# A transformer block and two further layers on one core: the identity is multiplied by itself in PE's waits at the stages' transitions

### Which function is being tuned?

```python
h = h + rms_norm(mix @ w_out, g_mix_post)                    # mix: attention and pooling of rms_norm(h) @ w_in
hn = rms_norm(h, g_ffn_pre)
h = h + rms_norm((silu(hn @ w_gate) * (hn @ w_up)) @ w_down, g_ffn_post)
h = h + sigmoid(h @ w_ple_gate) * rms_norm(p @ w_ple_proj, g_ple)
for l in range(2):
    proj = rms_norm_2(h, pre_norm[l]) @ w_in[l]              # layer 1 also rms_norm_2(h, kv_norm) @ w_kv
    y = concat(branch[l](proj) * silu(gate), memory_attention(proj, mem) * silu(g_mem)) @ w_out[l]
    h = h + rms_norm_2(y, post_norm[l])
```

### What was edited?

A new step, `Busy`, waits until its step's bank of PSUM is free and multiplies the identity by three copies of itself, 128 x 384 in float32, `n` times into that bank. The product or norm that comes next in the bank begins with `start=True` and overwrites it. `Busy` is put ahead of such steps, with counts from 2 to 18; a count of zero leaves the wait for the bank alone.

```diff
+        self.steady = self.ident.unsqueeze(1).broadcast_to((P, 3, P))
+class Busy(Step):
+    def __init__(self, k, st, n):
+        super().__init__(k)
+        self.st, self.n = st, n
+    def pe(self, pe):
+        k = self.k
+        k.bank_free(pe, self.st.bank)
+        for _ in range(self.n):
+            pe.matmul(k.ps[:, self.st.bank, 0:3 * P], k.ident, k.steady, start=True, stop=True)
 # mixer
+    weave(main, (0, [Busy(k, main[0], 3)]), ...
+    weave(vprods, (0, [Busy(k, vprods[0], 3)]), ...
+    weave(kv_prods, (2, [Busy(k, kv_prods[2], 4)]), ...
+    chain(..., second, [...] + [(4, [Busy(k, second[4], 6)]), (6, [Busy(k, second[6], 5)])], steady=(0, 5))
 # chain: steady=(0, 0) unless given
+    weave(second, ..., (7, [Busy(k, rows[0], steady[0]), rows[0], rs[0]]))
+    k.late = [..., (4, chains[1][8:] + [Busy(k, rows[1], steady[1]), rows[1], rs[1]])]
 # feed_forward
+        steady = [(2, [Busy(k, prods[2], 6)]), (3, [Busy(k, prods[3], 6)])]
+        weave(prods, *(steady + late if p == 0 else [(2, down)]))
+    weave(emb[0][:6], (0, [Busy(k, emb[0][0], 8)]), (2, [Busy(k, norms[0], 11), norms[0]]), ...
+    weave(emb[1][:6], ..., (2, [Busy(k, norms[1], 11), norms[1]] + splits[0][2:4]), ...
 # finish_layer
+    weave(first, (0, [Busy(k, first[0], (14, 18)[layer])]), ...
+        chain(k, ev, y, acc, second, back=..., steady=(10, 2))
 # layer_b (second: the first step of the last ST token products)
+    weave(main, ..., (2, [Busy(k, main[2], 6)]), (3, [Busy(k, main[3], 3)]), *late,
+          (main.index(second), [Busy(k, second, 8)]), ...
```

More of the change, by code:

```diff
@@ L2976, in mixer @@
     load_mem = [Dma(k, mem_rows[j], A["mem_2"].rearrange("b m d -> (b m) d")[toks[j], :], f"dma_x{j}") for j in range(2)]
-    yield from weave(main, (1, [turned[4]]), (2, [turned[5], split[4], Constants(k)]), (3, [turned[6], split[5]]), (4, [split[6], turned[7], split[7]]),
+    yield from weave(main, (0, [Busy(k, main[0], 3)]), (1, [turned[4]]), (2, [turned[5], split[4], Constants(k)]), (3, [turned[6], split[5]]), (4, [split[6], turned[7], split[7]]),
                      (4, [After(k, act=used, dve=used, pool=used)]), (9, [After(k, dve=[("made", "all")]), pooling]),
@@ L2994, in mixer @@
     turned = [("turn", st.id) for st in mem]
-    yield from weave(vprods, (2, [mem[0]]), (3, [mem[1], TurnRow(k, mem[0])]), (4, [TurnRow(k, mem[1]), After(k, act=pooled, dve=pooled, pool=pooled)]),
+    yield from weave(vprods, (0, [Busy(k, vprods[0], 3)]), (2, [mem[0]]), (3, [mem[1], TurnRow(k, mem[0])]), (4, [TurnRow(k, mem[1]), After(k, act=pooled, dve=pooled, pool=pooled)]),
                      (5, [SplitRow(k, mem[0])]), (6, [SplitRow(k, mem[1]), After(k, sp=turned, pool=turned), FirstBias(k, bias, att)]))
@@ L3020, in mixer @@
                                [("tokens_act", prods[0].id), ("tokens_dve", prods[1].id)]))
-    yield from weave(kv_prods, (0, [att_sq[0], pool_sq[0]]), (1, [att_r[0], pool_r[0]]), *by(2, splits[0], 2))
+    yield from weave(kv_prods, (2, [Busy(k, kv_prods[2], 4)]), (0, [att_sq[0], pool_sq[0]]), (1, [att_r[0], pool_r[0]]), *by(2, splits[0], 2))
     y = k.at(F, KT, S)
@@ L3032, in mixer @@
                      (4, [turns[0], x_dma[4]]), (5, [turns[1], x_dma[5]]), (6, [turns[2], x_dma[6]]), (7, [turns[3], x_dma[7]]))
-    yield from chain(k, ev, y, acc, second, [(1 + j, [turns[4 + j]]) for j in range(4)])
+    yield from chain(k, ev, y, acc, second, [(1 + j, [turns[4 + j]]) for j in range(4)] + [(4, [Busy(k, second[4], 6)]), (6, [Busy(k, second[6], 5)])], steady=(0, 5))
 class TurnX(Step):
@@ L3064, in dve, with chain @@
         dve.tensor_copy(k.x[:, 4:8, i * P:(i + 1) * P], k.ps[:, self.bank + 1, :].rearrange("p (a b) -> p a b", a=4)).then_inc(*s.xt_dve.up(i))
-def chain(k, ev, y, acc, second, extra=(), back=None):
+def chain(k, ev, y, acc, second, extra=(), back=None, steady=(0, 0)):
     r = k.halves(k.R)
@@ L3078, in chain @@
     there = [[After(k, dve=[back[h]])] if back else [] for h in range(2)]
-    yield from weave(second, *extra, (1, [norms[0]]), (2, there[0]), *by(2, chains[0], 2), (7, [rows[0], rs[0]]))
-    k.late = [(0, [norms[1]] + there[1]), (1, chains[1][:3]), (2, chains[1][3:6]), (3, chains[1][6:8]), (4, chains[1][8:] + [rows[1], rs[1]])]
+    yield from weave(second, *extra, (1, [norms[0]]), (2, there[0]), *by(2, chains[0], 2), (7, [Busy(k, rows[0], steady[0]), rows[0], rs[0]]))
+    k.late = [(0, [norms[1]] + there[1]), (1, chains[1][:3]), (2, chains[1][3:6]), (3, chains[1][6:8]), (4, chains[1][8:] + [Busy(k, rows[1], steady[1]), rows[1], rs[1]])]
 def feed_forward(k):
@@ L3097, in feed_forward @@
         prods = [Product(k, ws[i], x, hidden, i, h) for i, h in order]
-        yield from weave(prods, *(late if p == 0 else [(2, down)]))
+        steady = [(2, [Busy(k, prods[2], 6)]), (3, [Busy(k, prods[3], 6)])]
+        yield from weave(prods, *(steady + late if p == 0 else [(2, down)]))
         wd = [Weights(k, w_down[:, 2 * p + q:2 * p + q + 1, :], 1, D) for q in range(2)]
@@ L3123, in feed_forward @@
     yield from weave(down[:KT], (4, turn[:2]), (6, turn[2:]))
-    yield from weave(emb[0][:6], (2, [norms[0]]), (5, adds[0][0:2]))
+    yield from weave(emb[0][:6], (0, [Busy(k, emb[0][0], 8)]), (2, [Busy(k, norms[0], 11), norms[0]]), (5, adds[0][0:2]))
     yield from weave(down[KT:], (2, adds[0][2:4]), (5, adds[0][4:6]), (7, adds[0][6:8]))
-    yield from weave(emb[1][:6], (0, splits[0][0:2]), (2, [norms[1]] + splits[0][2:4]), (4, adds[1][0:1]), (5, splits[0][4:6]))
+    yield from weave(emb[1][:6], (0, splits[0][0:2]), (2, [Busy(k, norms[1], 11), norms[1]] + splits[0][2:4]), (4, adds[1][0:1]), (5, splits[0][4:6]))
     yield from weave(emb[0][6:] + emb[1][6:], (0, adds[1][1:2]), (1, adds[1][2:3]), (2, [norm_e[0]]), (4, splits[0][6:] + [norm_e[1]] + adds[1][3:]))
@@ L3217, in finish_layer @@
     yield from [norm.end(0, parts[0]), norm.end(0, parts[1]), *one[2:4], norm.end(0, parts[2]), *one[4:6], Prepare(k, one=True), *one[6:]]
-    yield from weave(first, (1, [norm.begin(1, range(4)), *back[:1]]), (2, [norm.end(1, parts[0]), *two[:2]]),
+    yield from weave(first, (0, [Busy(k, first[0], (14, 18)[layer])]), (1, [norm.begin(1, range(4)), *back[:1]]), (2, [norm.end(1, parts[0]), *two[:2]]),
                      (3, [norm.end(1, parts[1]), norm.begin(1, range(4, BT)), *two[2:4]]), (4, [norm.end(1, parts[2]), *two[4:6]]),
@@ L3221, in finish_layer @@
     if layer == 0:
-        yield from chain(k, ev, y, acc, second, back=[st.event() for st in back])
+        yield from chain(k, ev, y, acc, second, back=[st.event() for st in back], steady=(10, 2))
         return
@@ L3253, in layer_b @@
         main += [TokenProduct(k, pieces, x, j, ev, n) for j in range(ST)]
+        second = main[-ST]
     of_v = [("tokens_act", main[-2].id), ("tokens_dve", main[-1].id)]
@@ L3259, in layer_b @@
                              lambda i, iq: k.at(X + (6 + i) * S, S)[:, iq * P:(iq + 1) * P], X + 3072)
-    yield from weave(main, (1, k.keep[:1]), *late, (5, k.keep[1:]), (8, [After(k, dve=kept), fetch]), *slots_at(11, memory.slots()))
+    yield from weave(main, (1, k.keep[:1]), (2, [Busy(k, main[2], 6)]), (3, [Busy(k, main[3], 3)]), *late, (main.index(second), [Busy(k, second, 8)]), (5, k.keep[1:]), (8, [After(k, dve=kept), fetch]), *slots_at(11, memory.slots()))
     strip, lam_at = k.at(F + 16384, S), F + 17408
```

### What did one profiled run look like?

How to read it: one execution, slowest core, us unless ns; L and a number is a source line. 1 busy time by engine, 2 the same in 40 slices (tenths; PEclk the granted TensorE clock), 3 DMA queues, 4 the chain that set the end, 5 groups by cost and what they waited for, 6 DMA issues and landing times.

```text
span 3217.7 us, 49963 instructions
## 1 busy us (share of the span) xinstructions
PE 2847.2 (88%) x20746; PEld 2294.3 (71%) x20746; DVE 1695.8 (53%) x3047; ACT 978.0 (30%) x1832; POOL 676.8 (21%) x531
## 2 busy tenths in 40 slices
PE   7998878699999999869999977887878899999877
PEld 6776667588888888757788846777756678766655
DVE  3425565544444444576455227778745432377744
ACT  3214444311111111454221121222144222145552
POOL 2113233211101011063111102223202211122113
PEclk9998999899999999989999977989889899999988
DMA  3111032011111111113111200000032201111042
GB/s 99 50 54 45 14 100 73 25 59 46 46 49 50 46 53 40 46 53 105 53 34 46 76 21 2 3 29 3 3 99 79 87 32 35 34 40 37 30 127 95
DMA packets 200322, 162.45 MB, mean 50 GB/s; under 512 B 5232, under 2 KB 173850, under 8 KB 199586
## 3 DMA queue, kind: packets, MB, share of 16 engines
q1 hardware_dynamic: 200098, 159.26, 15.9%
HBM read 137.19 MB, written 22.05 MB: 49 GB/s over the span
## 4 chain that ended last, share of the span: by engine, by line
PE 72%; DVE 12%; ACT 6%; issue 5%; POOL 3%; DMA 2%; SPq 0%; DVEq 0%; ACTq 0%; POOLq 0%
PE ps L725 15%; PE ps L727 14%; PE ps L726 14%; PE ps L2291 7%; PE ps L1843 3%; PE ps L1767 2%; PE ps L1469 2%; PE ps L1471 1%; PE ps L1470 1%; ACT r L685 1%; PE ps L1834 1%; PE ps L777 1%; DVE r L690 1%; PE ps L779 1%; PE ps L778 1%
## 5 line engine op out<-in xcount | busy, mean ns | idle before, releaser
L725 PE MATMUL ps<-r,r 128*128 128x512 f32 (+1 forms) x2304 | 938.0, 407 | 96.8 <-DVE r L690 56.0
L726 PE MATMUL ps<-r,r 128*128 128x512 f32 (+1 forms) x2304 | 908.2, 394 | 0.0
L727 PE MATMUL ps<-r,r 128*128 128x512 f32 (+1 forms) x2304 | 907.7, 394 | 0.0
L725 PEld LDWEIGHTS ps<-r,r 128*128 128x128 f32 x2304 | 442.2, 192 | 229.6 <-DVE r L690 64.9
L671 POOL TENSOR_TENSOR sb<-sb 128x1024 f32<-128x1024 f32 x138 | 275.8, 2004 | 1301.8 <-DMA sb<-in_w_ffn_up 483.6
L726 PEld LDWEIGHTS ps<-r,r 128*128 128x128 f32 x2304 | 442.6, 192 | 93.7 <-issue 7.8
L727 PEld LDWEIGHTS ps<-r,r 128*128 128x128 f32 x2304 | 441.0, 191 | 94.0
L690 DVE TENSOR_TENSOR r<-sb,r 128x1024 fp32r<-128x1024 f32 x198 | 268.9, 1365 | 234.4 <-ACT r L685 234.1
L2291 PE MATMUL ps<-sb 64*64 64x64 f32 (+2 forms) x8832 | 298.6, 228 | 81.6 <-issue 47.8
L2291 PEld LDWEIGHTS ps<-sb 64*64 64x64 f32 (+1 forms) x8832 | 283.5, 138 | 106.7 <-issue 81.3
L685 ACT CAST r<-sb 128x1024 fp32r<-128x1024 f32 x198 | 204.9, 1043 | 215.9 <-POOL sb L671 215.8
(11 more groups left out here) (272 smaller groups left out, 3622.9 us busy)
## 6 DMA issues: line engine op xcount, KB each, us to landing
sb<-in_w_out SPq DMA_DIRECT2D x36, 512.0 KB, 4.1
sb<-in_a_w_in SPq DMA_DIRECT2D x29, 512.0 KB, 4.0
sb<-in_w_ffn_gate SPq DMA_DIRECT2D x22, 512.0 KB, 3.8
sb<-in_w_ffn_up SPq DMA_DIRECT2D x22, 512.0 KB, 3.9
sb<-in_w_ffn_down SPq DMA_DIRECT2D x22, 512.0 KB, 3.4
sb<-in_w_in SPq DMA_DIRECT2D x17, 512.0 KB, 4.1
sb<-in_x SPq DMA_DIRECT2D x16, 512.0 KB, 5.5
xs<-sb SPq DMA_DIRECT2D x4, 2048.0 KB, 9.7
```

The lines of the kernel that those rows point to most:

```text
L725: pe.matmul(self.out, w.hi[:, q, self.cols], hi, start=(q == 0), stop=False)
L726: pe.matmul(self.out, w.hi[:, q, self.cols], lo, start=False, stop=False)
L727: ins = pe.matmul(self.out, w.lo[:, q, self.cols], hi, start=False, stop=(q == w.nk - 1))
```

### What were the times without the change?

| | |
|---|---|
| time, median of 3 runs | 3220.7 us (3216.71 to 3222.69) |
| the profiled execution: span | 3217.7 us |
| mean granted TensorE clock, of full speed | 0.942 |
| PE busy with matmuls | 2847.2 us (88%) |
| VectorE, ScalarE, GpSimd busy | 1695.8, 978.0, 676.8 us |
| chain that ended last: PE, VectorE, ScalarE, issue, GpSimd | 72%, 12%, 6%, 5%, 3% |

### Faster or slower?

The edit cost 0.51% of the run time.

The kernel became slower: 3235.3 us (3233.8 to 3242.4), against 3221.1 us for the kernel before in the same series. The ratio is 1.0051, with a 95% interval of 1.0036 to 1.0065, where 0.9942 was forecast.

What follows compares the result with a forecast made beforehand. The prediction took PE's cold restarts after waits for VectorE or ScalarE as the cost to remove: fourteen times 1.7 us is 24 us, less about a quarter swallowed, some 18 us, giving 3202 us, between 3190 and 3215.

Steps and rivals of the forecast that it cites:

- A restart at 1.2 GHz costs PE 1.7 us: Product behind a wait, as at 553.46 us: 8 matmuls start at half clock, costing PE 8 x 0.2 = 1.7 us.
- A call of 384 columns takes 0.64 us: Each filling call on PE: 0.64 us for 384 columns, against about 0.86 us for 512, at full clock.
- The filling starts while the clock is still high and lies inside the wait, in all eighteen places: At PE's filled waits: the clock stays high throughout, and the product behind starts at once at 0.23 us a matmul.
- the waits of about 9 us that eleven calls were to fill: Ahead of L583: eleven calls fill 7.0 us of PE's 9.2 us wait.
- About a quarter of the gain is swallowed by the next wait: Over fourteen places, 24 us of PE time: about a quarter lost to the next wait on another engine.
- the forecast's 18 us: Whole kernel: what is left of fourteen times 1.7 us, 24 us, after about a quarter is swallowed; 0.6% less time.
- The two fillings ahead of the output products are worth little, since ScalarE sets the pace: Behind L1379: operand pieces arrive at ScalarE's pace, so a faster PE only waits longer; counted as worth little.
- The way to the other side, an overrun of 0.5 us in each of eighteen places at half clock, 3230 us: All eighteen places: calls at half clock, 1.28 us each, overrun waits by about 0.5 us; 3230 us; slower had chance 0.06.

### Why was the prediction wrong?

The forecast was 3202 us, 0.6% faster; the kernel took 3235.3 us, 0.5% slower.

**The main cause.** Of the 129 multiplications of the identity (the calls), 42 in five places begin in the course of PE's wait or at its end, or where PE had nothing to wait for, and PE does them while the work behind them could have run. With these five places taken out the kernel took 3220.45 us, 1.0003 of the kernel before (0.9992 to 1.0014); with them it took 1.0051. There are two kinds of them.

- At the first embedding product (8 calls), the long wait of PE was one for a bank of PSUM to be evicted by VectorE. At the second norm of that stage (11 calls) PE waited 9.2 us for sums, and the bank was evicted in the course of that wait, by the traces 3.7 us into it in the changed kernel and 6.9 us into it where these two places alone were filled. The calls wait for the same bank as the step behind them. So at the first place they begin when the wait is over, after 6.5 us of idle time and at a clock that had fallen meanwhile, and PE takes 7.5 us over them; at the second, what is left of the wait is too short for them. The kernel before with these two places alone filled took 3233.3 us, 1.0041 of its time (1.0024 to 1.0057). With the same 19 calls written to banks that had been evicted earlier it took 3219.9 us, 1.0000 (0.9988 to 1.0012). This is shown, by two kernels that differ in the banks alone.
- At the first norm of the embedding (11 calls), the last layer's token products (8) and the memory's third product (4) PE had no wait at all: the calls put off the next matmul by 7.1, 5.2 and 2.3 us. Behind the last layer's token products a wait of 6.6 us came 8.8 us later in the kernel before. With the embedding's three places taken out the ratio was 1.0028 (1.0016 to 1.0040), and with the 8 and the 4 taken out as well 1.0003. The eleven calls of the first norm weren't taken out alone: their 7.1 us are read from the trace, and the kernel before with all three embedding places filled (1.0055, 1.0039 to 1.0071) can't be told from the one without these eleven (1.0041).

How the 15 us divide among the five stays open: the parts don't add up. The calls of one place move what happens at another, as the two figures for the second norm's bank show (3.7 and 6.9 us).

**Step by step.**

- *A restart at 1.2 GHz costs PE 1.7 us: right, and a little low.* Behind the wait that ended at 553.46 us, the calls lay inside the wait, the clock stayed at 1.00, and the product behind ran at 0.23 us a matmul from its second on: from its first matmul to its last 5.4 us passed, where 7.2 us had. At the third product of the feed-forward part it was 2.1 us less. The Trainium skill, page "TensorE: Matmul & The Clock Gate", section "HAM oscillation — how this bites in real kernels", puts the loss at half of the time spent throttled. The trace agrees: the product that began cold in the kernel before spent 3.54 us at a clock of 0.50, and took 1.8 us longer.
- *A call of 384 columns takes 0.64 us: right.* Eleven took 7.09 us at a clock of 1.00, 0.645 us each.
- *The filling starts while the clock is still high and lies inside the wait, in all eighteen places: the step that failed.* It was read from one transition, at 553.46 us, and carried to the others. Three fillings began 3.7 to 6.5 us late, and four began where there was no wait; the waits of about 9 us that eleven calls were to fill lay at the embedding's second norm and behind it, and none at its first. The diff showed both: the call waits for its step's bank first, and a step's place in the list is not where the profile's longest waits lie.
- *About a quarter of the gain is swallowed by the next wait: mis-sized.* Of the forecast's 18 us nothing could be measured. With the 87 calls of the other thirteen places alone the mean clock rose from 0.942 to 0.948, and the time was 1.0003 of the kernel before (0.9992 to 1.0014), so that by the interval at most 0.08% was gained, some 2.6 us. One way in which the gain is lost is seen in the trace of that kernel: in the feed-forward part the product that ran at full clock was done 2.1 us sooner, and the next one waited 2.1 us longer for VectorE, whose two preparations of weights stayed 13.73 us apart. In two other kernels with the same calls at that place they were 11.57 us apart and the next product kept the 2.1 us, so the loss isn't certain at each place, and how the whole gain was lost stays open.
- *The two fillings ahead of the output products are worth little, since ScalarE sets the pace: right.* The one in the recurrent layer began 5.3 us late and put off its product by 6.1 us, and within 12 us the trace had made that up.
- *The way to the other side, an overrun of 0.5 us in each of eighteen places at half clock, 3230 us: near in time, wrong in mechanism.* Of the calls behind a late start, the eight and the fourteen ran at mean clocks of 0.66 and 0.78 and the eleven at 1.00; the three ahead of the program's first product ran at 0.54 and put nothing off. Most places didn't overrun at all.

### What carries over to other kernels?

Before a wait is filled, look at what ends it: a filler that waits for the same semaphore, here the eviction of a PSUM bank, begins when the wait ends, and all of it lies on the path of the work behind it. Check each place in the order of the engine's own program, one at a time, and let the filler write where nothing is pending. And look at the next wait of that engine before you count what the clock gives back: 87 calls that raised the clock gave no time that could be measured.

### What did the runs show of the hardware?

The granted clock fell inside waits of 5 to 7 us (a mean of 0.87 over a wait of 6.50 us, 0.75 over 5.60 us), and work that began after such a wait paid for it even if it was itself meant to keep the clock up: eight calls had a mean of 0.66 and took 7.5 us, where eight at the last layer's token products took 5.15 us at 1.00.

Executions of one program differ where VectorE and GpSimd meet. In the profiled executions of the changed kernel, and of a kernel that has calls at two places behind 1340 us alone, written to free banks, VectorE's rest of a weight block (L690, after the change L705) near 565 us took 2.8 us; in the changed kernel with the calls of two places moved to other banks it took 1.30 us. The three timelines in this order:

```profile
564.54 1.90 POOL L686 TENSOR_TENSOR sb<-sb 128x1024 f32<-128x1024 f32 x1
564.74 2.78 DVE L705 TENSOR_TENSOR r<-sb,r 128x1024 fp32r<-128x1024 f32 x1 [2.15 <-ACT r L700]
```

```profile
564.56 1.90 POOL L686 TENSOR_TENSOR sb<-sb 128x1024 f32<-128x1024 f32 x1
564.74 2.80 DVE L705 TENSOR_TENSOR r<-sb,r 128x1024 fp32r<-128x1024 f32 x1 [2.15 <-ACT r L700]
```

```profile
562.67 1.30 DVE L705 TENSOR_TENSOR r<-sb,r 128x1024 fp32r<-128x1024 f32 x1 [2.15 <-ACT r L700]
562.86 2.88 POOL L686 TENSOR_TENSOR sb<-sb 128x1024 f32<-128x1024 f32 x1
```

Here, whichever of the two began first was quick, and the other took about 1 to 1.5 us longer. The Trainium skill, page "SBUF — State Buffer", section "SBUF: two separate sides", says that a VectorE operation with two inputs in SBUF and a GpSimd operation that reads SBUF take a shared pair of ports in turn, the first for a whole instruction, while the other stands still. The three timelines agree. The second of these kernels has no filling near this place, and the kernel before, which does the same there, took 1.34 us, so these 1.5 us aren't the change's. When GpSimd begins inside a run of VectorE operations, either can come next: in two traces it began 0.22 us into one of them, and VectorE's next took 0.69 us in one trace and 1.76 us in the other.
